# The middle twelve k-tiles of a down-projection by one level of Strassen's algorithm

## The edit

The second group (k-tiles 16 to 27) no longer runs as 24 plain units. It runs as eight pairs of output tiles with seven operations each. An operation is 6 weight tiles against 288 columns. Four quarters of `g` (two of k, two of columns) are loaded, and four sums of quarters and all splits are made during the first group; three of the seven forms are stored to DRAM and loaded again. In the middle group VectorE, not GpSimd, makes the lo parts (768 columns), and also four sums of weight blocks and seven additions into `y` for each pair. The k-tiles of the last group are loaded in four parts, and its first two pairs of output tiles are interleaved.

```diff
-DN_GROUPS = ((0, 4, None), (4, 7, None), (7, 11, 0), (7, 11, 1))
+HM = KD // 2
+MID0, LAST0 = 4, 7
+MP = GRP // 2 * (LAST0 - MID0)          # 6
+MW = MP * P                             # 768
+N_FIRST = HM * MID0                     # 32
+N_MID = OPS * HM                        # 56
+LAST_PARTS = ((0, 7), (7, 10), (10, 13), (13, 16))
...
+FIRST_ORDER = [(mm, r) for mm in range(HM) for r in range(MID0)]
+LAST_ORDER = ([(0, mm, r) for r in range(LAST0, ROUNDS) for mm in range(2)]
+              + [(0, mm, r) for mm in range(2, HM) for r in range(LAST0, ROUNDS)]
+              + [(1, mm, r) for mm in range(HM) for r in range(LAST0, ROUNDS)])
... SyncE
+        for c_ in range(2):
+            for half in range(2):
+                quarter_load(2 * c_ + half, c_, half)
+        for q in range(7, N_FIRST):
+            first_unit_load(q)
+            if q == 14:
+                sp.wait_ge(g_lo, KD + 2)
+                form_store(O_A12, 4, 6)
+                form_store(O_S4, 5, 7)
+            if q == 20:
+                sp.wait_ge(g_lo, KD + 3)
+                form_store(O_A22, 5, 2)
+        for q, role in enumerate(DN_RAW):
+            sp.wait_ge(u_lo, MID_AT - 3 + q)
+            mid_load(0, role)
+        sp.wait_ge(form_stored, 16 + 96)
+        for q, o in enumerate(STAGED):
+            sp.wait_ge(u_used, MID_AT - 3 + q)
+            form_load(o)
+        sp.wait_ge(u_used, MID_AT)
+        last_g_load(0)
... ScalarE
+        def ring_hi(at_, raw):
+            act.wait_ge(u_used, at_ - SLOTS + 1)
+            n_ = raw.shape[-1]
+            sc.activation(uh[ring(at_)][:, 0:n_], raw, ACT.Copy).then_inc(u_hi, 1)
...
+        def quarter_hi(raw, to):
+            sc.activation(flat(gq[:, to]), flat(gq_raw[:, raw]), ACT.Copy).then_inc(g_hi, 1)
...
+        for q in range(3, N_FIRST):
+            first_hi_(q)
+            if q == 8:
+                act.wait_ge(quarter_landed, 32 + 128)
+                quarter_hi(2, 4)
+                quarter_hi(3, 5)
+            if q == 16:
+                act.wait_ge(g_sum, 8 + 4)
+                quarter_hi(2, 5)
+            if q == 18:
+                quarter_hi(0, 6)
+                quarter_hi(4, 7)
+            if q == 25:
+                act.wait_ge(form_stored, 16 + 96)
+                quarter_hi(1, 5)
+                quarter_hi(3, 2)
+        for m in range(HM):
+            for i, o in enumerate(mid_order(m)):
+                mid_hi(m, o)
+                if m == 2 and i == 3:
+                    last_g_hi(0)
... VectorE
+        def quarter_sum(to, a_, b_, op):
+            v.tensor_tensor(flat(gq_raw[:, to]), flat(gq_raw[:, a_]), flat(gq_raw[:, b_]), op).then_inc(g_sum, 1)
...
+        def first_sum(m):
+            if m % 2:
+                dve.wait_ge(u_used, first_last(m // 2) + 1)
             else:
-                dve.wait_ge(dn_ready, KD // 2 * grp + m // 2 + 1)
+                dve.wait_ge(dn_ready, m // 2 + 1)
+            v.tensor_copy(halves(y[:, m, :]), tile_out(2 * (m % 4))).then_inc(dn_done, 1)
...
         for m in range(KD):
+            first_sum(m)
+            if m == 3:
+                quarter_lo(0, 2, 4, 6)
+                quarter_lo(1, 3, 5, 7)
+            if m == 6:
+                dve.wait_ge(form_stored, 16 + 64)
+                quarter_sum(4, 1, 0, ALU.subtract)
+                quarter_sum(1, 3, 1, ALU.subtract)
+                dve.wait_ge(g_sum, 8 + 2)
+                quarter_sum(3, 1, 0, ALU.add)
+                dve.wait_ge(g_sum, 8 + 3)
+                quarter_sum(2, 2, 3, ALU.subtract)
...
+        for m in range(HM):
+            o_ = mid_order(m)
+            mid_lo(m, o_[0])
+            mid_s3(m)
+            mid_s1(m)
+            if m:
+                y_p2(m - 1)
+                y_p4(m - 1)
+            mid_lo(m, o_[1])
+            if m:
+                y_p3(m - 1)
+            mid_lo(m, o_[2])
+            if m < HM - 1:
+                mid_s2(m)
+            y_p1(m)
+            mid_lo(m, o_[3])
+            if m == HM - 1:
+                mid_s2(m)
+            y_p5(m)
+            mid_lo(m, o_[4])
+            mid_s4(m)
+            y_p7(m)
+            mid_lo(m, o_[5])
+            y_u(m)
+            mid_lo(m, o_[6])
+            if m == 3:
+                last_g_lo(0)
... GpSimd
-        for q in range(len(DN_ORDER)):
+        pool.wait_ge(u_lo, UP_OPS)
+        for q in range(N_FIRST):
...
+            ring_lo(UP_OPS + q, q)
+        pool.wait_ge(u_lo, LAST_AT)
+        for p_ in range(len(LAST_ORDER)):
+            ring_lo(LAST_AT + p_, p_)
... TensorE, first group
+                if r == MID0 - 1 and a == 0:
+                    m.then_inc(dn_ready, 1)
... TensorE, one operation of the middle group
+            for i in range(MP):
+                whk, wlk = uh[ring(at_)][:, i * P:(i + 1) * P], ul[ring(at_)][:, i * P:(i + 1) * P]
+                xhk, xlk = mid_form(o, i)
+                te.matmul(out, whk, xhk, start=opens and i == 0, stop=False, skip_group_check=again)
+                te.matmul(out, whk, xlk, start=False, stop=False, skip_group_check=again)
+                m = te.matmul(out, wlk, xhk, start=False, stop=i == MP - 1, skip_group_check=again)
+            m.then_inc(u_used, 1)
```

More of the change, by code:

```diff
@@ L142, in plain_at, with mid_order, mid_at, last_slot @@
     return IN_OPS + 4 + PLAIN.index(role)
-DN_ORDER = [(g, mm, r) for g, (r0, r1, _) in enumerate(DN_GROUPS) for mm in range(KD // 2) for r in range(r0, r1)]
+FIRST_ORDER = [(mm, r) for mm in range(HM) for r in range(MID0)]
+LAST_ORDER = ([(0, mm, r) for r in range(LAST0, ROUNDS) for mm in range(2)]
+              + [(0, mm, r) for mm in range(2, HM) for r in range(LAST0, ROUNDS)]
+              + [(1, mm, r) for mm in range(HM) for r in range(LAST0, ROUNDS)])
 DN_RAW = (A21, A11, A22, A12)
+MID_AT = UP_OPS + N_FIRST
+LAST_AT = MID_AT + N_MID
+def mid_order(m):
+    return EDGE_ORDER if m == HM - 1 else OP_ORDER
+def mid_at(m, o):
+    return MID_AT + OPS * m + mid_order(m).index(o)
+def last_slot(k):
+    return (k + KD - 7) % KD
 def in_order(n):
@@ L156, in in_seq, with ring, first_last, last_last @@
     return OPS * (n - IN0) + in_order(n).index(o)
[L159 to L169, removed]
+def ring(at_):
+    return (at_ - IN_OPS - 4) % SLOTS
+def first_last(mm):
+    return UP_OPS + GRP * mm + GRP - 1
+def last_last(half, mm):
+    return LAST_AT + max(p for p, (a, b, _) in enumerate(LAST_ORDER) if (a, b) == (half, mm))
 def down_unit(r, mm):
@@ L520, in view, with staged_at, mid_form, flat @@
         return mix[:, HK * half_k + k0:HK * half_k + k1, TH * half_t:TH * (half_t + 1)]
+    MID_SRC = {O_A11: A11, O_S1: A21, O_S3: A11, O_S2: A11, O_A12: A12, O_A22: A22, O_S4: A12}
+    Q_HI = {O_A11: 6, O_S1: 7, O_S3: 5, O_S2: 2}
+    Q_LO = {O_A11: 0, O_S1: 4, O_S3: 1, O_S2: 3}
+    STAGED = (O_A12, O_A22, O_S4)
+    def staged_at(o):
+        j = 3 * STAGED.index(o)
+        return [t[:, j:j + 3, :].rearrange("p k n -> p (k n)") for t in (xl, xh)]
+    def mid_form(o, i):
+        if o in Q_HI:
+            return gq[:, Q_HI[o], i, :], gq[:, Q_LO[o], i, :]
+        k = 3 * STAGED.index(o) + i // 2
+        cols = slice(TH * (i % 2), TH * (i % 2 + 1))
+        return xl[:, k, cols], xh[:, k, cols]
+    def flat(ap):
+        return ap.rearrange("p i n -> p (i n)")
     def smp_new(ap):
@@ new lines, in last_unit_load, with quarter_load @@
+        def last_unit_load(p_):
+            if p_ >= 4:
+                sp.wait_ge(u_lo, LAST_AT + p_ - 3)
+            elif DN_RAW[p_] == A11:
+                sp.wait_ge(u_sum, 4 * IN_N + 4 * (KF - UP0) + 4 * HM)
+            else:
+                sp.wait_ge(u_lo, mid_at(HM - 1, {A21: O_S1, A22: O_A22, A12: O_S4}[DN_RAW[p_]]) + 1)
+            _, mm, r = LAST_ORDER[p_]
+            unit_load(p_, r, mm)
+        def quarter_load(s_, c_, half):
+            rows = g_d[GRP * MID0:GRP * LAST0, :, TH * half:TH * (half + 1)].rearrange("(r c j) p n -> c j p r n", c=2, j=2)
+            for j in range(2):
+                sp.dma_start(gq_raw[:, s_].rearrange("p (r j) n -> p j r n", j=2)[:, j], rows[c_, j]
+                             ).then_inc(quarter_landed, 16)
@@ L790, in _, with form_store, form_load @@
+        def form_store(o, hi_, lo_):
+            for i, s_ in enumerate((hi_, lo_)):
+                sp.dma_start(form_d[STAGED.index(o), i], flat(gq[:, s_]).bitcast(F32)).then_inc(form_stored, 16)
+        def form_load(o):
+            for i, ap in enumerate(staged_at(o)):
+                sp.dma_start(ap.bitcast(F32), form_d[STAGED.index(o), i]).then_inc(form_landed[STAGED.index(o)], 16)
         sp.wait_ge(g_stored[1], 16 * 8)
         sp.wait_ge(g_stored[0], 16 * 8)
-        down_load(0)
+        first_unit_load(0)
@@ L793, in _ @@
         sp.wait_ge(u_used, at(KF - 1, O_A11) + 1)
         for r in range(2):
-            g_load(r, xh[:, GRP * r:GRP * r + GRP, :].bitcast(F32))
+            g_load(r)
         sp.wait_ge(u_used, at(KF - 1, O_A12) + 1)
         for r in range(2, 4):
```

(206 more changed lines are left out.)

155 lines of the change are left out of this document (93 added, 62 removed).

## The program it belongs to

```python
D_MODEL = 2048; D_FF = (11 * D_MODEL) // 4            # 5632
    h = x + rmsnorm(mix, lp['g_post_mix'])
    up = rmsnorm(h, lp['g_pre_ffn']) @ lp['w_up']
    c, new_hist = causal_dwconv(conv_hist, up, lp['w_conv'], lp['b_conv'])
    gate, val = jnp.split(c, 2, axis=-1)
    y = (jax.nn.gelu(gate) * val) @ lp['w_down']      # (T, 5632) @ (5632, 2048)
    return h + rmsnorm(y, lp['g_post_ffn']), k, vb, new_hist, va
```

## Baseline

| what | value |
|---|---|
| median of three runs | 2573.77 us |
| the profiled execution's own time | 2572.36 us |
| its span, first to last instruction | 2570.7 us |
| TensorE busy | 2503.6 us (97%) |
| VectorE, ScalarE, GpSimd busy | 1607.8, 1061.6, 644.3 us |
| mean granted TensorE clock | 0.993 |
| chain that ended last: TensorE's share | 88% |
| HBM read, written | 406.05 MB, 36.33 MB |

### Profiler output for the unedited kernel

The page is one execution under the profiler, slowest core; times in us unless marked ns, Lnnn a source line. Parts: engine busy times, 40 slices in busy tenths (PEclk is TensorE's granted clock), DMA queues, the critical chain, the costliest instruction groups (busy, mean ns, idle before and its releaser), DMA issues.

```text
span 2570.7 us, 50065 instructions
## 1 busy us (share of the span) xinstructions
PE 2503.6 (97%) x19932; PEld 2405.9 (94%) x19932; DVE 1607.8 (63%) x2251; ACT 1061.6 (41%) x1534; POOL 644.3 (25%) x512
## 2 busy tenths in 40 slices
PE   8999999999989999999999999999999999999997
PEld 8999877777779998999999999999999999999996
DVE  7877355444454578988888888888887212131247
ACT  7433244433444454444444444444444222222332
POOL 3000322121228200111111111111111433335774
PEclk9999999999999999999999999999999999999998
DMA  4343799999986453333333333333334432424644
GB/s 171 126 131 117 241 379 367 367 371 353 356 324 238 160 191 109 108 105 113 112 105 101 108 108 113 109 109 113 106 103 166 144 110 82 161 86 141 214 159 150
DMA packets 155558, 445.24 MB, mean 173 GB/s; under 512 B 25520, under 2 KB 47536, under 8 KB 153840
## 3 DMA queue, kind: packets, MB, share of 16 engines
q1 hardware_dynamic: 138784, 413.26, 46.0%
q10 hardware_dynamic: 15024, 24.70, 2.7%
q0 software_dynamic: 1568, 4.72, 0.5%
HBM read 406.05 MB, written 36.33 MB: 172 GB/s over the span
## 4 chain that ended last, share of the span: by engine, by line
PE 88%; DVE 6%; issue 2%; DMA 2%; ACT 1%; ACTq 1%; POOL 0%; SPq 0%; DVEq 0%
PE pb L2613 12%; PE pb L2615 12%; PE pb L2614 12%; PE pb L2657 7%; PE pb L2660 7%; PE pb L2659 7%; PE pb L456 3%; PE pb L2525 3%; PE pb L2527 3%; PE pb L2526 3%; PE pb L458 3%; PE pb L457 3%; PE pb L2299 2%; PE pb L2297 2%; PE pb L2298 2%; PE pb L2405 2%
## 5 line engine op out<-in xcount | busy, mean ns | idle before, releaser
L2613 PE MATMUL pb<-reg,uh 128*128 128x288 f32 x2352 | 695.3, 296 | 4.8 <-DVE ul L1982 3.7
L2615 PE MATMUL pb<-reg,ul 128*128 128x288 f32 x2352 | 694.3, 295 | 0.0
L2614 PE MATMUL pb<-reg,uh 128*128 128x288 f32 x2352 | 690.7, 294 | 0.0
L1194 ACT ACTIVATE uh<-ua 128x1024 fp32r<-128x1024 f32 x294 | 310.5, 1057 | 421.3 <-PE pb L2615 197.8
L2613 PEld LDWEIGHTS pb<-reg,uh 128*128 128x128 f32 x2352 | 441.2, 188 | 5.9 <-DVE ul L1982 4.6
L2614 PEld LDWEIGHTS pb<-reg,uh 128*128 128x128 f32 x2352 | 443.9, 189 | 0.0
L2615 PEld LDWEIGHTS pb<-reg,ul 128*128 128x128 f32 x2352 | 442.2, 188 | 0.0
L1982 DVE TENSOR_TENSOR ul<-ua,uh 128x1024 fp32r<-128x1024 f32 x294 | 358.4, 1220 | 103.1 <-ACT uh L1194 103.1
L1438 POOL TENSOR_TENSOR ul<-ua,uh 128x1024 fp32r<-128x1024 f32 x120 | 291.7, 2439 | 288.7 <-ACT uh L1294 287.8
L2657 PE MATMUL pb<-xl,uh 128*128 128x288 f32 x1024 | 302.9, 296 | 5.2 <-POOL ul L1438 5.2
L2659 PE MATMUL pb<-xh,uh 128*128 128x288 f32 x1024 | 301.8, 295 | 0.0
(11 more groups left out here) (301 smaller groups left out, 5187.2 us busy)
## 6 DMA issues: line engine op xcount, KB each, us to landing
ua<-in_wstream SPq DMA_DIRECT2D x292, 512.0 KB, 3.4
pg<-in_kpages SPq DMA_DIRECT2D x128, 512.0 KB, 5.8
pg<-in_vpages SPq DMA_DIRECT2D x128, 512.0 KB, 6.0
wraw<-in_wstream SPq DMA_DIRECT2D x46, 512.0 KB, 3.7
ia<-in_wstream SPq DMA_DIRECT2D x36, 512.0 KB, 3.5
wraw<-in_wstream ACTq DMA_DIRECT2D x32, 512.0 KB, 6.5
wmore<-in_wstream SPq DMA_DIRECT2D x30, 512.0 KB, 3.8
g_d<-gv SPq DMA_DIRECT2D x44, 288.0 KB, 2.1
```

Source lines behind the costliest of these rows:

```text
L1194: sc.activation(uh[q % SLOTS][:], ua[src][:], ACT.Copy).then_inc(u_hi, 1)
L2613: te.matmul(out, whk, xhk, start=opens and k == 0, stop=False, skip_group_check=again)
L2614: te.matmul(out, whk, xlk, start=False, stop=False, skip_group_check=again)
L2615: m = te.matmul(out, wlk, xhk, start=False, stop=k == HK - 1, skip_group_check=again)
```

## On the chip

Run time stayed within half a per cent, up by 0.41%.

The changed kernel takes 2584.65 us (median of six, 2581.66 to 2585.77); the kernel before takes 2572.86 us beside it. The ratio is 1.0041, 95% interval 1.0031 to 1.0051: slower by 11.8 us (8 to 13 by the interval), where 10 us faster was forecast.

What follows compares the result with a forecast made beforehand. The prediction took TensorE to bound the stretch and summed 2573.8 - 19.0 (matmuls) + 5 (first-group wait) + 3 (extra splits) + 1 (changeovers) = 2563.8 us. It predicted 2563.5 us, range 2557.0 to 2568.5.

Steps and rivals of the forecast that it cites:

- The saving: Middle group: 1152 matmuls fall to 1008; the 144 that go, at 0.132 us each, are worth 19.0 us.
- ScalarE's wait for the sums of quarters: First group: after copying unit 16 ScalarE waits for VectorE's four sums; unit 17 comes late, TensorE waits about 5 us.
- the only large wait in the first group: First group: the sum held one wait there, before unit 17, about 5 us, and no other.
- The changeover to the last group: End of the middle group: changeovers to and from that group together cost TensorE about 1 us.
- the seven extra splits: Middle group: splits made for the last group, about 5 us of work, cost TensorE some 2 to 3 us.
- The way to a slower kernel: Middle group: VectorE pays 1.73 us per 768 columns, 22.8 us a pair against 16.6; about 2611 us, held unlikely.

## Looking back

### Why the prediction was wrong

**The main cause.** The change removed the work it meant to, and lost more than that to waits that come from the order of work in the engines' in-order queues. The largest loss is in the first group, whose matmuls did not change: 17.1 us, of which 8.3 come from one store in SyncE's queue that the prediction did not weigh. Moving two pieces of work to a later place in their queues, with nothing taken away, brought the time from 2584.7 to 2570.2 us, under the 2572.9 of the kernel before; making four more such moves (two at the start of the last group, two in the middle group) brought it to 2557.9 us.

**The saving: right.** The middle group drops from 1152 matmuls to 1008, which at 0.132 us each was to bring 19.0 us. With the waits moved away it took 135.2 us against 152.3, so 17.1 us are really there. In the changed kernel as it stands the group brought 11.7 us (140.6 against 152.3).

**ScalarE's wait for the sums of quarters: the right mechanism, and a total right partly by luck.** The forecast was that ScalarE, waiting for four sums that VectorE makes, would copy unit 17 late and cost TensorE 5 us. TensorE waited 4.0 us before unit 17 (the four sums took 1.95 us each and not 2.07), and then ran 14 matmuls at half the clock (0.50 of full, 0.24 us apart), 1.5 us more, which stood in no term. With ScalarE's wait put one unit later alone, the kernel took 2577.75 us, 6.9 less.

**The step that failed: that this was the only large wait in the first group.** In the first group, the one before the Strassen part, the prediction weighed ScalarE's queue and VectorE's against the schedule of units, and left out SyncE's. There a store of a prepared form of `g` waits 39.7 us for a split that VectorE makes after evacuating tile 8, and the loads of the next weight units stand behind it. TensorE waited 6.0 us before unit 21 and lost 2.2 us more at half the clock: 8.3 us that stood nowhere in the sum. With that store put four units later alone, the kernel took 2575.1 us, 9.5 less. The schedule that served for the first wait would have shown the place: tile 8 is ready halfway through unit 19, about 9.5 us before unit 21 is due, and evacuation and split (2.7), the issue of two stores (0.8), the load (8.5), copy and subtraction (3.5) make 15.5 us. It would not have shown the size: a load takes 3.3 us in the kernel before, and with that the same chain gives a wait of about 1 us. The other 5 us are the load's delay behind the two stores.

**The changeover to the last group: mis-sized.** Both changeovers, to and from the middle group, had 1 us in the sum. The last group took 6.4 us longer than before. Two additions that free PSUM banks came late, one behind three splits (1.8 us), one behind a square that ScalarE makes after a further copy (2.6 us), and 1.5 us went at half the clock. The interleaving of the first two pairs was taken as harmless; it cut the time to free a bank from 4.5 units to 1.5 (counted from the order of units; the interleaving was not taken back in any run). With the two additions made earlier, on top of the two moves above, the last group went from 212.2 to 207.2 us.

**The middle group: mis-sized by about half.** Forecast were 3 us for the seven extra splits that prepare the last group, and a part of the 1 us for the changeovers. TensorE waited 6.9 us there in six waits, 3.1 of them in the first two operations, where VectorE's first subtraction of the group stands behind the last evacuation of the group before; the rest follow the blocks of seven splits that ScalarE and VectorE make without a break. With the first subtraction moved up and the blocks spread over three pairs, 0.6 us of waits remained, and the kernel went from 2565.6 to 2557.9 us.

**The half clock: no term.** TensorE lost 5.2 us in three stretches at half the clock behind waits; the prediction priced a wait at its length alone.

**The way to a slower kernel: not the one that came.** As the strongest way to a slower kernel the prediction had VectorE pay in the middle group what it pays beside GpSimd, 1.30 us for 576 columns and so 1.73 us for 768. It paid 0.95 us. The 1.30 us is no price of one instruction either: it is the mean of twelve splits of 0.75 us and four of 2.95 us in the kernel before. The kernel became slower on another path.

The sum as it came out, between first and last matmul of the down-projection (566.1 us before, 577.9 after): -19.0 for the matmuls, +17.1 in the first group and up to the first matmul of the middle one, +7.3 in the middle, +6.4 in the last, +11.8 us in all. That this is also the difference of the medians is chance: the part ahead of the down-projection, the same in all kernels, took 2.5 us less in this trace of the changed kernel (the traces enter the down-projection between 1982.1 and 1986.5 us). The waits and the stretches at half the clock that were singled out (5.5, 8.3, 1.7, 5.1 and 5.9) make 26.5 of the 30.8. Of the remaining 4.3 us the starts of the matmuls show some 3.8: the gaps of those waits are 0.1 to 0.4 us longer than the rows of waits say (1.8 in all), the short waits at the start of the first group grew by 0.7, and in the middle group short gaps make 0.9 and a pitch of 0.1326 us and not 0.1322 makes 0.4.

### What to carry to other kernels

When new work goes into the queues of engines that also feed the bottleneck, write down for each queue, the one that issues DMAs included, what stands behind each new wait, and compare the time at which the wait can end with the time at which the bottleneck needs what stands behind it. Place a wait at the latest unit whose successors still tolerate it, and spread blocks of secondary work over the slack of several periods. Count a transfer put between loads that feed the bottleneck twice, for the time it holds the queue and for the time it delays the landing of the loads behind it. An operation count that falls by an eighth in one stage is worth nothing if neighbouring stages, whose work is unchanged, lose the same in waits.

### What the runs showed of the hardware

The half clock comes after a wait is over, and not after every wait. In the changed kernel TensorE ran at 1.0 for 1.1 us after the 4.0 us wait, then 3.3 us at 0.50. The wait of 2.6 us at the start of the last group was followed by such a stretch in the changed kernel and with both moves in the first group (ScalarE's wait for the sums and SyncE's store, each put later), but not with the store alone moved; with ScalarE's wait alone moved the stretch came there behind the 1.8 us wait and not behind the 2.6 us one. The wait of 2.2 to 2.9 us at the start of the first group stands in all seven kernels and was followed by such a stretch only in the fastest variant, 2557.9 us (14 matmuls from 1987.2 us on, 1.5 us). With those two moves and the two at the start of the last group none came in the down-projection. A wait of this kind costs its length and, at times, 1.5 to 2.2 us more.

VectorE's subtraction with two inputs from SBUF, 576 columns, takes 0.75 us where GpSimd is idle as it starts, and 2.8 to 3.0 us where it meets a subtraction of GpSimd that has just begun. The changed kernel, seven splits in the middle group with GpSimd idle (4.76 us in all, as each starts 0.67 us after the one before), and nine at the changeover, 2345 to 2366 us:

```profile
2273.53 4.76 DVE L2345 TENSOR_TENSOR xh<-xh,xl 128x576 fp32r<-128x576 f32 x7
```

```profile
L2345 DVE TENSOR_TENSOR xh<-xh,xl 128x576 fp32r<-128x576 f32 x9 | 19.3, 2203 | 0.0
```

GpSimd's subtractions over the nine:

```profile
2345.19 8.17 POOL L1606 TENSOR_TENSOR ul<-ua,uh 128x1024 fp32r<-128x1024 f32 x3 [155.25 <-DVE ul L2388]
2355.98 11.61 POOL L1606 TENSOR_TENSOR ul<-ua,uh 128x1024 fp32r<-128x1024 f32 x4 [2.62 <-ACT uh L1417]
```

The mean of 2.20 us mixes the two durations. Six of the nine run beside GpSimd's instructions and take 2.82 to 2.97 us; the three from 2354.62 on start in GpSimd's pause of 2.6 us and take 0.74. GpSimd pays too: its 1024 columns take 2.4 us alone and 2.9 in the same stretch. In the kernel before, four of 16 splits take 2.95 us and twelve 0.75, which is the mean of 1.30 us of the earlier trace rows. The Trainium skill, "SBUF — State Buffer", section "SBUF: two separate sides", says that the two engines share a pair of ports as an exclusive lock for the whole instruction, and that the loser blocks; for a VectorE instruction with two SBUF inputs this holds against a GpSimd instruction that reads SBUF. By that rule, the trace agrees: each of the six slow splits starts while a GpSimd subtraction runs and ends 0.61 us after it.
